# Overlaid stage buffers, first loads issued one stage earlier, and a tighter merged order in a fused hybrid layer

### What does this kernel compute?

```python
z = rmsnorm(x, norm_mix) @ w_in            # one combined projection, 1024 -> 6416
o_a = rmsnorm(gla(q, k, v, log_a, state)) * silu(gg)     # recurrence, 4 heads
o_b = windowed_attention(sq, sk, sv, sinks)              # 16 heads, window 128
h = x + (sigmoid(ga) * (o_a @ w_branch_a) + sigmoid(gb) * (o_b @ w_branch_b)) @ w_out
xn = rmsnorm(h, norm_ffn)
q = xn @ peer_w_q                          # 8 heads x 2 halves
# per head: best 16 of 128 keys of each half, best 16 of their 256 pairs
# -> 128 experts per token out of 16384
act = gelu(einsum('pd,ped->pe', xn, u[idx]))
y = rmsnorm(h + einsum('pe,ped->pd', gate * act, v[idx]), norm_final)
```

### What does the change do?

The rooms of project (from the second span on), mix and feed get fixed places in the shared region, so that a part of a later stage lies where an earlier stage's part has died. Some waits for a whole stage become waits for the one part whose place is taken: the projection's rows are loaded while the feed makes its queries, the first piece of projection weights and the norm begin there too, the first mix loads of a group begin before the projection's last chunk, the sample's first seven loads in the last mix tile, and the feed's first gates and weight pieces in the last mix tile or the sample stage. Chunk `sq` is projected before `v`. The planned distances between stages become shorter. Later spans square into PSUM (`J.junk = X`). The cut diff:

```diff
-KINDS = (["gq"] * 2 + ["gk"] * 2 + ["v"] * 4 + ["sq"] * 4 + ["gg"] * 4 + ["ga"] * 4 + ["gb"] * 4)
+KINDS = (["gq"] * 2 + ["gk"] * 2 + ["sq"] * 4 + ["v"] * 4 + ["gg"] * 4 + ["ga"] * 4 + ["gb"] * 4)
...
-        for i in range(count):
+        for x in ((5.0, 9.0, 12.0) if before else (12.0, 16.0, 20.0))[:count]:
             self.item_x.append(x), self.item_us.append(2.7)
-            x += 4.0
-        x += 3.0
+        x += 3.2 if before else 7.0
...
-            place = spans[-1].end() + 8.0
+            place = spans[-1].end() + 3.0
             for t in MIX_PHASES[g - 1]:
                 mix_at[t] = (place, stretch)
                 place += MIX_US * stretch
             if g == FEEDS - 1:
-                sample_at = (place + 16.0, stretch)
-                place += 16.0 + SAMPLE_US * stretch
-            feed_at[g] = (place + (4.0 if kept(g) else 10.0), stretch)
+                sample_at = (place + 8.0, stretch)
+                place += 8.0 + SAMPLE_US * stretch
+            feed_at[g] = (place + (2.0 if kept(g) else 8.0), stretch)
...
+        def rows_free(g):
+
+            return feed(g.index, q_at(g.index, 3, 0))
...
         def project_rows(sp, g, r):
-            yield g.at(0.0)
             if g.index:
-                after_feed(sp, g.index)
...
+                yield rows_free(g)
+                sp.wait_ge(h_stored, 16 * tiles_by(g.index))
+                sp.wait_ge(f_xn_ready, tiles_by(g.index))
...
         def project_weights(sp, g, r):
             for c in range(CHUNKS):
-                yield g.at(0.5) if c < 2 else g.at(g.item_x[g.chunk_item[c - 1] - 1] + 4.5)
-                q = CHUNKS * g.index + c
-                if c < 2 and g.index:
+                if c == 0 and g.index:
+                    yield rows_free(g) + 0.2
...
+                else:
+                    yield g.at(0.5) if c < 2 else g.at(g.item_x[g.chunk_item[c - 1] - 1] + 4.5)
+                if c == 1 and g.index:
                     after_feed(sp, g.index)
...
+        def norm_from(g, i):
+
+            return (g.base - 12.0, g.base - 7.5, g.at(2.5))[i] if g.index else x_at(g, i)
...
         def mix_loads(sp, t):
             if mix_first(t):
-                yield mix(t, -4.0)
-                if t == 0:
-                    after_items(sp, early, early.items_until("sq"))
-                    sp.wait_ge(b_stored, 16 * GLA_HEADS)
-                else:
-                    after_project(sp, spans[mix_phase(t)])
+                span = spans[mix_phase(t)]
+                yield mix(t, -4.0) if t == 0 else span.at(span.item_x[span.chunk_item[CHUNKS - 1]] + 1.0)
+                after_items(sp, span, span.items_until("sq"))
+                sp.wait_ge(b_stored, 16 * GLA_HEADS * (span.index + 1))
+                if t:
+                    sp.wait_ge(m_done, span.last_item(CHUNKS - 2) + 1)
                 load_gla(sp, t)
+                load_keys(sp, t)
+                if t:
+                    yield span.at(span.end_x)
+                    sp.wait_ge(m_done, span.item0 + span.items)
                 load_swa(sp, t)
...
         def sample_loads(sp):
             r, cols = N_, slice(SEQ, TOK)
-            yield sample(-4.0)
-            sp.wait_ge(oa_stored, 16 * (TILES - FEED_TILES[KEPT][0]))
-            sp.wait_ge(ob_stored, 16 * (TILES - FEED_TILES[KEPT][0]))
-            sp.wait_ge(S_ready, HEADS0)
+            yield mix(TILES - 1, 61.5)
+            sp.wait_ge(kq_ready, HEADS0)
+            sp.wait_ge(sc_done, HEADS0)
...
         def feed_gates(sp, g):
             for j in range(KT):
-                yield feed(g, 0.2 if j < 2 else br_at(g, j - 2) + 2 * wide(g) + 2.5)
...
+                elif kept(g):
+                    yield mix(tiles_by(g) - 1, 66.0)
+                    sp.wait_ge(S_ready, GLA_HEADS * tiles_by(g))
+                else:
+                    yield sample(108.2)
+                    after_sample_states(sp)
...
         def feed_pieces(sp, g):
             for j in range(PIECES):
-                yield keys_at(g) if j < RING else feed(g, piece(g, j - RING) + 0.2)
...
+                elif not kept(g):
+                    yield sample(108.0)
+                    after_sample_states(sp)
+                elif j < 2:
+                    yield mix(tiles_by(g) - 1, (57.0, 61.0)[j])
+                    sp.wait_ge((kq_ready, sc_done)[j], GLA_HEADS * tiles_by(g))
```

More of the change, by code:

```diff
@@ L209, in shared, with parts_of, project_room @@
             return room
[L211 to L222, removed]
-            def fill(r, sb):
-                if not apart:
-                    project_parts(tag, n, r, sb)
+        def parts_of(late, n):
+            return late[:, 0:n], late[:, n:2 * n], late[0:RANK, 2 * n:3 * n]
+        def project_room(tag, n):
+            def fill(r, sb):
+                late = sb(tag + "late", [P, 2 * D])
+                r.x = [late[:, 0:D], late[:, D:2 * D], late[:, 0:D]]
+                r.z, r.la, r.low = parts_of(late, n)
+                r.g_mix = sb(tag + "g_mix", [P, D])
+                r.w_decay = sb(tag + "w_decay", [RANK, GLA_HEADS * DK])
+                r.junk = sb(tag + "junk", [P, D], mybir.dt.bfloat16)
                 r.xh = sb(tag + "xh", [P, KT, n], F32R)
@@ new lines, in placed @@
+        def placed(name, at, shape, dt=F32):
+            if at == 0:
+                with nc.sbuf_tensor(name, shape, dt) as tensor:
+                    return tensor
+            with nc.sbuf_tensor(name + "_low", [P, at], F32):
+                with nc.sbuf_tensor(name, shape, dt) as tensor:
+                    return tensor
+        hold = placed("m_hold", HOLD_AT, [P, 2, GROUP_TILES, D])
+        RING_AT, SMALL_AT, MERGE_AT, ROWS_AT = 0, 6144, 7680, 10752
+        W1_AT, XH_AT, XL_AT, WH_AT, STAT_AT, W0_AT, STAGE_AT = 0, 2176, 5248, 8320, 10496, 10520, 12696
@@ new lines, in layer_stage @@
+        SCORES_AT = HOLD_AT - 2 * GROUP_TILES * 2 * NKEYS
+        M = Room()
+        M.oaT = hold[:, 0, :, :].rearrange("p i (k n) -> p i k n", k=KT)
+        M.obT = hold[:, 1, :, :].rearrange("p i (k n) -> p i k n", k=KT)
+        M.q = placed("q", 0, [P, GLA_HEADS, P])
+        M.k = placed("k", 512, [P, GLA_HEADS, P])
+        M.b = placed("b", 1024, [P, GLA_HEADS, P])
+        M.kk = placed("kk", 1536, [P, KV_HEADS, 2, P])
+        M.sq = placed("sq", 2048, [P, KT, P])
+        M.rel = placed("rel", 3072, [P, 2, SUBS, P])
@@ new lines, in layer_stage @@
+        M.pT = M.rel[:, 1, :, :].rearrange("p (i a) n -> p i a n", i=2)
+        M.mask = placed("mask", 5120, [P, 2, 2 * P])
+        M.causal = placed("causal", 5632, [P, P])
+        M.gn = placed("gn", 5760, [P, DV])
+        M.sinks = placed("sinks", 6016, [P, SWA_HEADS])
+        M.stat = placed("p_stat", 6032, [P, 4, GLA_HEADS])
+        M.m = placed("m", 6048, [P, 4, SWA_HEADS])
+        M.e_sum = placed("e_sum", 6112, [P, SWA_HEADS])
+        M.qt = placed("qt", SMALL_AT, [P, 2, P])
+        M.qb = placed("qb", SMALL_AT + 256, [P, 2, P])
@@ L320, in sample_fill @@
+        M.eb = placed("eb", SMALL_AT + 512, [P, 2, P])
+        M.kp = placed("kp", SMALL_AT + 768, [P, 2, P])
+        M.kpT = placed("kpT", SMALL_AT + 1024, [P, 2, P])
+        M.scm = placed("scm", SMALL_AT + 1280, [P, 2, P])
+        M.s = placed("s", MERGE_AT, [P, SWA_HEADS, 2 * P])
+        M.oa = placed("oa", MERGE_AT + 4096, [P, D])
+        M.squares = placed("squares", MERGE_AT + 5120, [P, D], mybir.dt.bfloat16)
+        M.vv = placed("vv", MERGE_AT + 5632, [P, 2, KV])
         def sample_fill(r, sb):
@@ L353, in sample_fill @@
             r.pT_new = sb("n_pT_new", [STEPS, SEQS, P])
[L355 to L369, removed]
@@ L371, in layer_stage @@
-        M, N_ = shared(mix_fill), shared(sample_fill)
-        F = shared(feed_fill)
+        N_ = shared(sample_fill)
+        F = Room()
+        F.oaT = F.xnT = M.oaT
+        F.obT = M.obT
+        F.hs = hold[:, 1, :, :]
+        F.ring = placed("f_ring", RING_AT, [P, RING, KT * WIDTH])
+        F.gates = placed("f_gates", SMALL_AT, [P, 2, 2, BLOCK])
+        F.mT = placed("f_mT", MERGE_AT, [P, KT, BLOCK])
+        F.xn = placed("f_xn", ROWS_AT, [P, 2, D])
+        F.g_ffn = placed("f_g_ffn", ROWS_AT + 2048, [P, D])
@@ new lines, in layer_stage @@
+        F.stat = placed("f_stat", ROWS_AT + 3072, [P, GROUP_TILES, 4])
+        F.keys = placed("f_keys", SMALL_AT, [P, 2 * HEADS, NKEYS])
+        F.q_sb = placed("f_q_sb", SMALL_AT + 2048, [P, 2, BLOCK])
+        F.s_sb = placed("f_s_sb", SCORES_AT, [P, 2, GROUP_TILES, 2 * NKEYS])
+        J = Room()
+        J.xh = placed("jb_xh", XH_AT, [P, KT, BLOCK], F32R)
+        J.xl = placed("jb_xl", XL_AT, [P, KT, BLOCK], F32R)
+        J.wh = placed("jb_wh", WH_AT, [P, KT * SMALL], F32R)
+        J.stat = placed("jb_stat", STAT_AT, [P, GROUP_TILES, 4])
@@ new lines, in layer_stage @@
+        J.b_decay = placed("jb_b_decay", STAT_AT + 12, [P, GLA_HEADS])
+        J.w = [placed("jb_w0", W0_AT, [P, KT * SMALL]), placed("jb_w1", W1_AT, [P, KT * SMALL])]
```

(106 more changed lines are left out.)

130 lines of the change are left out of this document (52 added, 78 removed).

### Where does the old version spend its time?

One profiled execution on the slowest core, in us unless ns is written; L12 is line 12 of the kernel. 1 busy time (PEld: TensorE's weight loads), 2 busy tenths in 40 slices (PEclk: granted clock), 3 DMA queues, 4 the chain that ended last, 5 costly groups with the idle time before them and its releaser, 6 DMA issues.

```text
span 3882.8 us, 40041 instructions
## 1 busy us (share of the span) xinstructions
PE 2987.4 (77%) x14004; PEld 1670.0 (43%) x14004; DVE 2344.8 (60%) x5917; ACT 831.8 (21%) x1969; POOL 2223.7 (57%) x2188
## 2 busy tenths in 40 slices
PE   7998778699777798789867678688966666666668
PEld 7987567578534455467743223235500000001111
DVE  3333788676587653676667667456476666666540
ACT  5474411243245201142224301000100000000000
POOL 0000455655576654675556667667777776776775
PEclk9999789899877899899987866799977777778999
DMA  3445699999999999999999999999999999999998
GB/s 140 156 156 195 235 358 414 388 396 412 384 388 388 390 409 394 377 398 413 412 374 398 395 358 383 410 409 412 412 410 409 409 409 409 409 409 390 409 410 335
DMA packets 434609, 1433.14 MB, mean 369 GB/s; under 512 B 50664, under 2 KB 119848, under 8 KB 414040
## 3 DMA queue, kind: packets, MB, share of 16 engines
q0 software_dynamic: 313344, 1140.99, 74.6%
q1 hardware_dynamic: 121064, 289.60, 20.0%
HBM read 1375.43 MB, written 56.16 MB: 369 GB/s over the span
## 4 chain that ended last, share of the span: by engine, by line
DMA 39%; PE 32%; DVE 9%; POOL 9%; issue 5%; ACT 5%; SPq 2%; POOLq 0%; ACTq 0%; DVEq 0%; PEldq 0%
DMA e_v_rows<-in_v,e_expT 18%; DMA e_u_rows<-in_u,e_expert 13%; PE e_o_ps L2362 6%; POOL e_v_rows L2052 5%; DVE e_u_rows L2278 4%; POOL e_u_rows L2042 4%; PE X L1919 4%; PE X L1884 3%; PE X L1901 2%; PE X L942 2%; PE X L944 1%; PE X L943 1%; DMA jb_w<-in_w_big 1%; DMA n_st<-in_state 1%; PE e_o_ps L942 1%
## 5 line engine op out<-in xcount | busy, mean ns | idle before, releaser
L2042 POOL DMA_INDIRECT e_u_rows<-in_u,e_expert x1024 | 1061.9, 1037 | 1242.1 <-DVE e_dots L2278 652.3
L2362 PE MATMUL e_o_ps<-e_v_rows,e_zw 128*32 128x512 f32 x4352 | 1173.9, 747 | 484.5 <-DMA e_v_rows<-in_v,e_expT 470.8
L2052 POOL DMA_INDIRECT e_v_rows<-in_v,e_expT x1088 | 1097.7, 1009 | 374.7 <-issue 305.1
L2278 DVE CUSTOM_DVE_ANT_0 e_u_rows<-e_u_rows,X 128x1024 f32<-128x1024 f32 x674 | 818.8, 1216 | 381.8 <-DMA e_u_rows<-in_u,e_expert 255.5
L2362 PEld LDWEIGHTS e_o_ps<-e_v_rows,e_zw 128*32 128x32 f32 x4352 | 200.2, 122 | 1335.2 <-DMA e_v_rows<-in_v,e_expT 1008.5
L2278 DVE CUSTOM_DVE_ANT_0 e_u_rows<-e_u_rows,e_xn 128x1024 f32<-128x1024 f32 x414 | 502.3, 1217 | 122.7 <-DMA e_u_rows<-in_u,e_expert 122.3
L1884 PE MATMUL X<-m_hold,f_ring 128*128 128x384 f32 (+1 forms) x768 | 233.4, 461 | 30.4 <-DMA f_ring<-in_w_feed 24.1
L896 DVE TENSOR_TENSOR jb_wl<-jb_w,jb_wh 128x512 fp32r<-128x512 f32 (+1 forms) x200 | 132.1, 689 | 168.2 <-ACT jb_wh L810 164.3
L1919 PE MATMUL X<-m_hold,f_ring 128*128 128x384 f32 (+1 forms) x768 | 231.1, 455 | 0.9 <-issue 0.7
L942 PE MATMUL X<-jb_xh,jb_wh 128*128 128x384 f32 x544 | 190.6, 350 | 15.5 <-DVE jb_wl L896 15.2
L1884 PEld LDWEIGHTS X<-m_hold,f_ring 128*128 128x128 f32 x768 | 146.0, 194 | 120.8 <-issue 29.5
(11 more groups left out here) (314 smaller groups left out, 4315.6 us busy)
## 6 DMA issues: line engine op xcount, KB each, us to landing
f_ring<-in_w_feed SPq DMA_DIRECT2D x60, 1024.0 KB
jb_w<-in_w_big SPq DMA_DIRECT2D x48, 1024.0 KB, 8.0
ja_w<-in_w_big SPq DMA_DIRECT2D x24, 1024.0 KB, 5.0
a_ring<-in_w_feed SPq DMA_DIRECT2D x20, 1024.0 KB
e_v_rows<-in_v,e_expT POOLq DMA_INDIRECT x1088, 15.6
e_u_rows<-in_u,e_expert POOLq DMA_INDIRECT x1024, 14.5
z_feat<-jb_stage SPq DMA_DIRECT2D x64, 192.0 KB
e_sc<-scores SPq DMA_DIRECT2D x35, 256.0 KB, 6.2
```

Source lines behind the costliest of these rows:

```text
L2042: pool.indirect_dma_start(u_ring[:, count % U_RING, :], None, u_dram, bass.IndirectOffsetOnAxis(ap=index, axis=0)).then_inc(u_got[count % ...
L2052: pool.indirect_dma_start(v_ring[:, count % V_RING, :], None, v_dram, bass.IndirectOffsetOnAxis(ap=expT[:, t % 2, n:n + 1], axis=0)).then_ ...
L2278: dve.tensor_tensor_reduce(u_ring[:, count % U_RING, :], u_ring[:, count % U_RING, :], rows, 1.0, 0.0, ALU.mult, ALU.add, dots[:, t % 2, h ...
L2362: last = pe.matmul(o_ps[32 * j:32 * (j + 1), cols], zw[:, part % 2, j, hot_col:hot_col + 32], v_ring[:, (first + j) % V_RING, cols], start ...
```

### How fast was the old version?

| | |
|---|---|
| time, median of 3 | 3888.34 us (3885.28 to 3890.5) |
| profiled execution | 3884.57 us, span 3882.8 us |
| TensorE matmul busy | 2987.4 us (77%) |
| VectorE busy | 2344.8 us (60%) |
| GpSimd busy | 2223.7 us (57%) |
| ScalarE busy | 831.8 us (21%) |
| moved by DMA | 1433.14 MB, of which indirect gathers 1140.99 MB |
| chain that ended last | DMA 39%, PE 32%, DVE 9%, POOL 9%, issue 5%, ACT 5% |

### What happened to the run time?

Run time stayed within half a per cent, up by 0.24%.

The changed kernel took 3897.55 us (median of 10, 3895.04 to 3902.75) against 3887.97 us of the kernel before: a ratio of 1.0024, with a 95% interval of 1.0016 to 1.0032. It is slower by about 9.5 us. The profiled execution has a span of 3896.8 us, 14.0 us more than before; both kernels move 1433.14 MB.

The account below looks back on a forecast made before the run. The 16 DMA engines were taken to bound the kernel from about 500 us on. From 3888 us, 11 us for the dips and 4 us for the first stage come off: 3873 us, between 3845 and 3893 us.

Parts of the forecast that it names:

- After 500 us the DMA engines are the limit: From about 500 us to the end the 16 DMA engines limit; shorter dense work pays only under 411 GB/s.
- The dips at the stage changes: Five stretches at stage changes with 349 to 380 GB/s, 37 us against 411; 0.3 of it, 11 us, comes back.
- The first stage, 4 us: First stage: queries' chunk comes before the values, so a chunk's 6.20 us store may leave the path, 4 us.
- The strongest other way: At stage heads TensorE waits with fewer expert sums, fetches stop; 97 us of waits grow a seventh, 3902 us; slower 0.15.

### Why was the prediction wrong?

The prediction was 3873 us, faster; the change measured 3897.55 us, slower by 0.24% (ratio 1.0024, 1.0016 to 1.0032). **The main cause is that the early loads make VectorE wait, at the head of a projection or inside the sample, and with it the gathers that set the time.** With the projection's early loads put off to the feed's last query and the sample's to its own head, and all else of the change kept, the kernel took 3874.4 us (ratio 0.9965), 23.1 us less than as changed. Alone the two gave 13.1 and 10.3 us. The shorter planned distances between the stages are a second cost: put back alone, they gave 10.0 us.

- *After 500 us the DMA engines are the limit, and dense work pays only where they fall under 411 GB/s.* This held. Added up over the stretches, what the changed kernel moved less than the kernel before, its gains set against its losses, is 11.9 us at 410 GB/s, of the 14.0 us between the two profiled spans.
- *The dips at the stage changes keep a DMA share of 0.98 to 1.00 (1.01 in one of them), so most of each is a slower kind of transfer that stays; 11 of 37 us come back.* This is the step that failed, and in two ways. First, the sum had only gains in it: I priced what loads win by being early and put what they hold up at nothing. Instead of giving 11 us back, the five dips together moved 21.7 us of transfer less in the changed kernel; over the whole head of the second projection (680 to 840 us) it fell from 390 to 357 GB/s, which is 33x160/410 = 12.9 us. Second, three of the dips were not fixed by the kind of transfer: with the loads late and the rest of the change kept, the two at the heads of the projections rose from 380 to 397 and from 376 to 407 GB/s and the one in the sample from 349 to 385, with the same bytes, 13.0 us together. The two at the heads of the mix stayed and became deeper (350 to 314, 364 to 344), 8.2 us. Why is open: the mix's first loads were moved ahead too, and no run puts them back.
- *What the early loads hold up.* About 2.6 MB for the projection went onto SyncE's queue ahead of the feed's own score store; the store took 23.06 us to land, the scores' load and the next weight piece stood behind it, and the feed's last score store was issued at 715.4 us instead of 704.8 us. With the same loads put behind the feed's last weight piece, ScalarE's wait for score stores fell from 19.6 to 4.9 us. The Trainium skill, "DMA: Bandwidth & Descriptors" (section "Queues, rings and completion order"), says that each DMA engine takes an issuing engine's descriptors in ring order. The trace agrees: in that kernel the one score store left behind the loads took 19.3 us to land, and no engine waited for it.
- *Why the held-up feed stops the gathers.* The change also planned the projection's norm before the planned end of the feed ahead of it. VectorE reached it at 696.5 us, ScalarE's square came at 715.29 us, VectorE stood 20.0 us and GpSimd, whose 8 `u` buffers come free by VectorE's dot products, 16.1 us. VectorE had dot products behind the norm in its order and did none for 20.0 us. The Trainium skill, "Perfetto Trace Analysis" (section "Tensor Engine Instruction (MATMUL, LD_WEIGHTS)"), calls the execution queues of ScalarE, VectorE and GpSimd strictly first in, first out; the trace agrees. With the norm planned later and the loads still early, TensorE waited 12.5 us for feed weights as much as ever, but the gathers at most 6.2 us, and the kernel took 3885.2 us.
- *The sample.* The loads that ended VectorE's wait of 27.0 us at its first instruction gave it a wait of 25.3 us at the third of the sample's states, whose buffer the first must leave, because SyncE's other loads and a store of 30.31 us stand between, and GpSimd's waits for VectorE between 2180 and 2400 us rose from 41.0 to 52.9 us. The gathers were no longer stopped at the head, and the first states and small loads took 67.5 us to get out. With these loads back at the head that took 37.3 us, GpSimd waited 34.6 us, and the kernel took 3887.2 us. That the running gathers slow these loads is argued from their times, not shown by a run of its own.
- *The first stage, 4 us.* This term was too large. The first gather began at 398.03 us instead of 400.42 us, 2.4 us earlier, and by 480 us the lead was 0.8 us. The 6.20 us store of a projection chunk, from which the term was read, is not in the chain any more, but no run shows that the lead came from it.
- *The strongest other way (closer stages, TensorE waits, row buffers fill, 3902 us).* Its end was right and its path only in part; that its figure lies near the measured time is luck. The gathers did stop at the heads of stages, but it was VectorE that stood; TensorE's three waits that the prediction summed to 97 us fell to 49 us (36.5 to 4.5 for the rows, 33.1 to 30.0 for attention's inputs, 27.1 to 14.2 for the branch rows), and of its waits for first loads only the one for the sample's state grew, from 6.9 to 32.6 us. The closer distances do share in the slowdown: with them as before and the early loads kept, the kernel took 3887.5 us, although both waits of VectorE stayed (20.2 us at the norm). They cost in other stretches, 14.2 us by the rates there. Whether they still cost once the loads are late is open: 3868.4 us with the old distances and both groups of loads late, ratio 0.9946 (0.9925 to 0.9966), beside 0.9965 (0.9953 to 0.9978).

What the change wins lies for the most part outside those dips. The second feed's first gates and weight pieces are issued from 485 us on instead of from 513 us, where the DMA engines had room: 480 to 520 us rose from 272 to 341 GB/s, 69x40/410 = 6.7 us, and TensorE's wait of 12.2 us for feed weights is gone. In the third feed VectorE's wait for the scores fell from 31.9 to 9.5 us and GpSimd's longest stop from 23.0 to 4.3 us; 1520 to 1560 us rose from 327 to 412 GB/s, 8.3 us.

Putting back the head's loads and norm alone, in every later projection, gave 3892.7 us: the head of the second projection recovered (387 GB/s), but other stretches lost. One part of that is shown: in the third feed GpSimd stands 20.0 us again, and 1520 to 1640 us moved 390 GB/s in place of 411. With the loads early and only the norm late the stop is the same (21.1 us), but the early loads fill it, 407 GB/s; with the norm early and the loads late it does not arise, and 411 GB/s are moved without them. The rest of that loss is not explained.

### What carries over to other kernels?

An early load is not free because nobody waits for it: it takes its place in a queue, and the store or load of the running stage that is issued behind it becomes late. It paid here where the DMA engines still had room (6.7 us at the second feed). Put it behind the last transfer that the running stage needs, and move its consumer ahead in an in-order engine only as far as all engines really are by then. Where gathers set the time, look at each stage head for the engine that frees their buffers, here VectorE, and not for the engine with the most work or the largest waits.

### What did the runs show of the hardware that was not expected?

- With 2.6 MB of early loads and two weight pieces ahead on the queue and gathers beside it, a store of 256 KB took 23.06 us to land, where the median of the eight score stores between 600 and 720 us is 10.3 us. With the loads issued later, the one store behind them took 19.3 us.
- SyncE's issue of the same small strided loads differed: the second to fourth load of the cached and new keys in the sample stage took 4.78 to 6.58 us each in the changed kernel, and 0.63 to 2.89 us with the sample's loads back at the head. Gathers were being issued beside them in both; what makes the difference is not shown.
- A DMA share near 1.0 did not mean that nothing could be won: 1610 to 1650 us had 1.00 and 376 GB/s before, 1.02 and 407 GB/s with the loads late.
